# Latent heads' outputs made transposed, constant products in TensorE's waits, another split of the dispatched columns and 8 KB down pieces

**Trace summary.** The page is one execution under the profiler, slowest core; times in us unless marked ns, Lnnn a source line. Parts: engine busy times, 40 slices in busy tenths (PEclk is TensorE's granted clock), DMA queues, the critical chain, the costliest instruction groups (busy, mean ns, idle before and its releaser), DMA issues.

```text
span 873.7 us, 13507 instructions
## 1 busy us (share of the span) xinstructions
PE 815.7 (93%) x4686; PEld 457.1 (52%) x4686; DVE 316.8 (36%) x855; ACT 263.5 (30%) x616; POOL 58.7 (7%) x65
## 2 busy tenths in 40 slices
PE   4999989799999999998999989997999999999987
PEld 2445764565555555544444468555555555554443
DVE  1554851742222222223222558228322222222232
ACT  2212642323232232223310247223232322322230
POOL 0333000000000000000042210010000000000000
PEclk9999999899999999999999989998999999999999
DMA  9651000999999999999154400039899999999941
GB/s 336 227 195 47 13 1 1 407 354 419 416 418 417 417 418 417 417 419 395 66 183 166 144 14 2 1 126 420 349 417 417 417 417 419 416 418 418 412 159 49
DMA packets 55922, 243.81 MB, mean 279 GB/s; under 512 B 4048, under 2 KB 6736, under 8 KB 39248
## 3 DMA queue, kind: packets, MB, share of 16 engines
q1 hardware_dynamic: 55040, 242.35, 69.4%
q10 hardware_dynamic: 848, 1.03, 0.3%
HBM read 242.31 MB, written 1.05 MB: 279 GB/s over the span
## 4 chain that ended last, share of the span: by engine, by line
PE 73%; DVE 8%; SPq 6%; DMA 6%; issue 3%; ACT 2%; POOL 1%; DVEq 0%; ACTq 0%; POOLq 0%
PE PS L1799 19%; PE PS L1545 12%; PE PS L1831 10%; PE PS L1872 6%; PE PS L1711 6%; PE PS L1843 6%; PE PS L1517 5%; DMA ring<-in_w_up 5%; SPq L575 4%; PE PS L1767 2%; SPq L579 2%; PE PS L1553 1%; PE PS L1560 1%; SPq L522 1%; PE PS L1644 1%
## 5 line engine op out<-in xcount | busy, mean ns | idle before, releaser
L1799 PE MATMUL PS<-ring,aT 128*64 128x256 f32 x1984 | 225.5, 380 | 6.1 <-DMA ring<-in_w_up 6.1
L1799 PEld LDWEIGHTS PS<-ring,aT 128*64 128x64 f32 x1984 | 142.1, 137 | 106.6 <-issue 44.9
L1831 PE MATMUL PS<-ring,ocat 128*64 128x512 f32 x512 | 123.5, 604 | 0.0
L1545 PE MATMUL PS<-ring,aT 128*128 128x512 f32 (+1 forms) x256 | 109.5, 584 | 6.4 <-ACT aT L771 4.0
L1433 DVE TENSOR_TENSOR ocat<-ocat,PS 128x128 f32<-128x128 f32 x64 | 18.4, 288 | 209.1 <-ACT ocat L936 205.6
L1545 PEld LDWEIGHTS PS<-ring,aT 128*128 128x128 f32 x256 | 48.6, 194 | 64.5 <-issue 63.0
L932 ACT ACTIVATE ocat<-PS 128x256 f32<-128x256 f32 x64 | 24.6, 384 | 179.3 <-PE PS L1799 179.3
L1843 PE MATMUL PS<-pdt,tok 64*128 64x512 f32 x496 | 74.1, 417 | 1.1 <-DVE tok L1458 1.1
L926 ACT ACTIVATE pdt<-PS,aT 128x512 fp32r<-128x512 f32 x62 | 42.6, 688 | 104.4 <-PE PS L1831 104.4
L1872 PE MATMUL PS<-ring,aT 128*128 128x512 f32 x128 | 55.9, 593 | 2.6 <-DVE aT L1063 2.6
L1843 PEld LDWEIGHTS PS<-pdt,tok 64*128 64x128 f32 x496 | 41.9, 184 | 31.2 <-issue 23.1
(11 more groups left out here) (258 smaller groups left out, 785.5 us busy)
## 6 DMA issues: line engine op xcount, KB each, us to landing
ring<-in_w_gate SPq DMA_DIRECT2D x64, 1024.0 KB, 15.6
ring<-in_w_up SPq DMA_DIRECT2D x64, 1024.0 KB, 17.7
ring<-in_w_down SPq DMA_DIRECT2D x64, 1024.0 KB, 18.1
ring<-in_w_in SPq DMA_DIRECT2D x6, 2048.0 KB, 13.8
ring<-in_w_out SPq DMA_DIRECT2D x4, 2048.0 KB, 9.3
ring<-in_w_ple_gate SPq DMA_DIRECT2D x4, 2048.0 KB, 20.6
ring<-in_w_in SPq DMA_DIRECT2D x2, 1664.0 KB, 14.1
w_proj<-in_w_ple_proj SPq DMA_DIRECT2D x2, 1024.0 KB, 11.5
```

The costliest lines, as they stand in the source:

```text
L1545: ins = mm(PS[:, b, 0:n], aT[:, k, t * P:(t + 1) * P], w[:, k, :], start=(k == 0), stop=(k == KD - 1))
L1799: ins = mm(PS[half * BLK:(half + 1) * BLK, GU_BANK, 0:FF], xb, w[half][:, k, :], start=(k == 0), stop=(k == KD - 1))
L1831: ins = mm(PS[half * BLK:(half + 1) * BLK, bank_, :], hT[:, r % 2, k, :], w[:, k, half * CB:(half + 1) * CB], start=(k == 0), stop=(k == K ...
```

**Timings so far.**

- time, median of 3 runs: 877.45 us (874.59 to 877.58)
- the profiled execution: its own time, its span: 875.5 us, 873.7 us
- PE, DVE, ACT busy: 815.7, 316.8, 263.5 us
- 104 to 112 us (attention): PE, DVE busy: 7.61, 7.25 of 8 us
- 168 to 177 us (dispatch): PE, DVE busy; granted clock: 8.27, 8.02 of 9 us; 0.68
- 187 to 345 us (experts): PE busy: 157.5 of 158 us
- 345 to 395 us (last experts): PE busy; DMA: 47.09 of 50 us; 417 GB/s
- 402 to 410 us (before the gate): granted clock: 1.00

**Task.**

```python
h = x
for i in range(DEPTH):
    a = rms_norm(h, attn_norm[i])
    z = a @ w_in[i]
    c_q, c_kv, k_rope, dq, dk, dv = jnp.split(z, offsets, axis=-1)
    o_mla = mla_group(...)     # 8 heads: softmax(q k) v, v of 64 columns; output 512 columns
    o_diff = diff_group(...)   # 4 heads: map 0 - lambda * map 1, then rms_norm(o, subln); output 512 columns
    h = h + jnp.concatenate([o_mla, o_diff], axis=-1) @ w_out[i]
    m = rms_norm(h, ffn_norm[i])
    h = h + hierarchical_moe(m, ...)   # top-1 group of 4, top-2 of its 8 experts, width 256
    gate = jax.nn.sigmoid(rms_norm(h, ple_norm[i]) @ w_ple_gate[i])
    h = h + gate * (p[i] @ w_ple_proj[i])
return h
```

**Change tried.** Five things change.

- Latent heads: a pair of heads is multiplied so that the output comes with features on partitions and tokens along the row (`latent_values`), and the row sums are made by TensorE too, by a product with ones of the same shape; `output_pair` takes the reciprocal of a 128x256 tile of sums and multiplies it into `aT` directly. ScalarE no longer sums these rows.
- Differential heads: they are still made with tokens on partitions, then transposed by `turn_diff`, four transposes for each tile, and copied by one ScalarE instruction each. Their mean squares and their scaling come one pair of maps earlier. The output projection runs over k = 4 to 7 (differential), then 0 to 3, and waits for the last latent pair before k = 3. `w_out` is loaded in the matching row order.
- Dispatch: ScalarE copies the column groups 0, 1, 2, 3, 5 and VectorE 4, 6, 7, where each took four.
- Constant products (`spare`): two of 512 columns ahead of the positions' product and two behind it, one of 256 columns ahead of the gate's first transposes and one behind them.
- Down weights: the row order is changed so that a partition's 8 KB is one piece and not two of 4 KB; the hidden columns are transposed in the matching order.

The diff, without changes of stage counts and indices:

```diff
     for l in range(DEPTH):
         for j, v in ((0, attn_norm), (2, ffn_norm), (3, ple_norm)):
             gain[:, l, j] = v[l].reshape(P, KD)
-        for hd in range(DH):
-            gain[64 + 16 * hd:80 + 16 * hd, l, 1] = diff_subln[l].reshape(DV // KD, KD)
+        gain[:, l, 1, KD // 2:] = diff_subln[l][:, None]
         cq[:, 2 * l:2 * l + 2] = q_a_norm[l].reshape(P, 2)
         ckv[:, l] = kv_a_norm[l]
         for j, v in enumerate((mla_q_norm, mla_k_norm)):
...
 S_BANK = (4, 5, 6, 7)
 T_BANK = (2, 3)
 O_BANK = (0, 1)
+DT_BANK = (1, 5)
 DISP_BANK = (4, 6, 7, 0, 1, 2, 3, 6)
 PROJ_BANK = (6, 7, 0, 1)
+ACT_K, DVE_K = (0, 1, 2, 3, 5), (4, 6, 7)
 GU_BANK, H_BANK, Y_BANK, LAST_BANK = 4, 5, 6, 7
+NTH = {0: 0, 2: 1, 3: 2}
+OUT_K = (4, 5, 6, 7, 0, 1, 2, 3)
 class Stage:
...
                     dst = ring[:, s * SLOT:s * SLOT + 1024]
                 elif kind[:3] == "out" or kind[:4] == "gate":
                     c = int(kind[-1])
-                    w = w_out if kind[:3] == "out" else w_ple_gate
-                    src = w[layer].rearrange("(p k) n -> p k n", k=KD)[:, :, c * CB:(c + 1) * CB]
+                    w = w_out[layer].rearrange("(k p) n -> p k n", p=P) if kind[:3] == "out" else \
+                        w_ple_gate[layer].rearrange("(p k) n -> p k n", k=KD)
+                    src = w[:, :, c * CB:(c + 1) * CB]
                     dst = slots(item, KD, CB)
                 sp.dma_start(dst, src).then_inc(arrived[s], 16)
...
                     sp.dma_start(weights(r, part_), src.rearrange("o p n -> (o p) n")).then_inc(gu_arrived[r], 16)
             def load_down(layer, e, r):
-                src = w_down[layer].rearrange("g e (k p) d -> (g e) p k d", p=P)[ds(e, 1)]
-                sp.dma_start(weights(r, 2).rearrange("p (k d) -> p k d", k=KF),
-                             src.rearrange("o p k d -> (o p) k d")).then_inc(down_arrived[r], 16)
+                src = w_down[layer].rearrange("g e (p k) d -> (g e) p (k d)", k=KF)[ds(e, 1)]
+                sp.dma_start(weights(r, 2), src.rearrange("o p n -> (o p) n")).then_inc(down_arrived[r], 16)
             def block_over(done, it, r):
...
                         act.wait_ge(*s_T.at(l, m - 1))
                     kind, hd = (0, m) if m < MAPS else (1, m - MAPS)
                     b = S_BANK[m % 4]
+                    if m >= MAPS:
+                        act.activation(prb[:, m % 2, 0:P], PS[:, b, 0:P], ACT.Exp, bias=nbias[:, m, 0:1],
+                                       scale=qsc[:, kind, 0, 0, hd:hd + 1])
+                        act.activation(prb[:, m % 2, P:3 * P], PS[:, b, P:3 * P], ACT.Exp, bias=nbias[:, m, 1:2],
+                                       scale=qsc[:, kind, 0, 1, hd:hd + 1]).then_inc(s_exp.sem, 1)
+                        return
                     act.activation(prb[:, m % 2, 0:P], PS[:, b, 0:P], ACT.Exp, bias=nbias[:, m, 0:1],
                                    scale=qsc[:, kind, 0, 0, hd:hd + 1], accum_out=sums[:, m, 0:1])
                     act.activation(prb[:, m % 2, P:3 * P], PS[:, b, P:3 * P], ACT.Exp, bias=nbias[:, m, 1:2],
...
                     if m + 2 < 16:
                         softmax(m + 2)
                     act.wait_ge(*s_T.at(l, m + 2))
-                    if m >= 2:
+                    if m > MAPS:
+                        act.wait_ge(*s_OT.at(l, (m - MAPS) // 2))
+                    elif m >= 2:
                         act.wait_ge(*s_O.at(l, m))
                     act.activation(prT[:, 1, :], PS[:, T_BANK[1], 0:384], ACT.Copy).then_inc(s_Ts.sem, 1)
                     if m + 3 < 16:
                         softmax(m + 3)
-                    if m == MAPS + 2:
+                    if m == MAPS:
                         act.wait_ge(*s_od.at(l))
                         act.activation(junk.rearrange("p (t n) -> p t n", t=TT), ocat[:, :, 512:1024],
                                        ACT.Square).then_inc(s_junk.sem, 1)
                 for t in range(TT):
-                    evac(l, 1, t)
+                    act.wait_ge(*s_dT.at(l, t + 1))
+                    act.activation(aT[:, 4:8, t * P:(t + 1) * P], bank(DT_BANK[t]).rearrange("p (k t) -> p k t", k=4),
+                                   ACT.Copy, scale=g_in[:, l, 1, 4:5]).then_inc(s_dTc.sem, 1)
                 square(l, 1, 0)
                 square(l, 1, 1)
...
                 proj_copy(3)
                 act.activation(table[:, :], cst[:, C_G4:C_G4 + 1], ACT.Silu)
-                for k in range(1, KD, 2):
-                    if k == KD - 1:
+                for k in ACT_K:
+                    if k == ACT_K[-1]:
                         act.wait_ge(*s_ctl.at(l))
                         rounds_, before = round_counts(act)
                     act.wait_ge(*s_disp.at(l, k + 1))
...
                     link(red_(mx[:, m, 1:2], PS[:, b, P:3 * P], AX.X, ALU.max))
                     tt(nbias[:, m, :], mx[:, m, :], qsc[:, kind, 1, :, hd], ALU.mult).then_inc(s_nb.sem, 1)
+                def output_pair(m):
+                    c = (m - MAPS) // 2
+                    dve.wait_ge(*s_OT.at(l, c + 1))
+                    scale = rtmp[:, 0:SEQ]
+                    link(nc.vector.reciprocal(scale, PS[:, O_BANK[0], SEQ:2 * SEQ]))
+                    tt(aT[:, c, :], PS[:, O_BANK[0], 0:SEQ], scale, ALU.mult).then_inc(s_OTe.sem, 1)
                 def output(m):
                     dve.wait_ge(*s_O.at(l, m + 1))
                     link(nc.vector.reciprocal(rinv[:, m, :], sums[:, m, :]))
                     b = O_BANK[m % 2]
-                    if m < MAPS:
-                        src = bank(b).rearrange("p (t n) -> p t n", t=TT)[:, :, 0:DV]
-                        dst = ocat[:, :, 512 + DV * (m // 2):512 + DV * (m // 2 + 1)]
-                        w = rinv[:, m, :].unsqueeze(2).broadcast_to([P, TT, DV])
-                        if m % 2 == 0:
-                            tt(dst, src, w, ALU.mult).then_inc(s_Oe.sem, 1)
+                    src = bank(b).rearrange("p (t n) -> p t n", t=TT)[:, :, 0:DV]
+                    dst = ocat[:, :, 512 + DV * (m // 2):512 + DV * (m // 2 + 1)]
+                    w = rinv[:, m, :].unsqueeze(2).broadcast_to([P, TT, DV])
+                    if m % 2 == 0:
+                        tt(dst, src, w, ALU.mult).then_inc(s_Oe.sem, 1)
+                    else:
+                        link(ts(rinv[:, m, :], rinv[:, m, :], neglam[:, l:l + 1], None, ALU.mult))
+                        tmp = rtmp[:, 0:TT * DV].rearrange("p (t n) -> p t n", t=TT)
+                        tt(tmp, src, w, ALU.mult).then_inc(s_Oe.sem, 1)
+                        dve.wait_ge(*s_Oe.at(l, m + 1))
+                        ins = tt(dst, dst, tmp, ALU.add)
+                        if m == MAPS - 1:
+                            ins.then_inc(s_od.sem, 1)
                         else:
-                            link(ts(rinv[:, m, :], rinv[:, m, :], neglam[:, l:l + 1], None, ALU.mult))
-                            tmp = rtmp[:, 0:TT * DV].rearrange("p (t n) -> p t n", t=TT)
-                            tt(tmp, src, w, ALU.mult).then_inc(s_Oe.sem, 1)
-                            dve.wait_ge(*s_Oe.at(l, m + 1))
-                            ins = tt(dst, dst, tmp, ALU.add)
-                            if m == MAPS - 1:
-                                ins.then_inc(s_od.sem, 1)
-                            else:
-                                link(ins)
-                    else:
-                        hd = m - MAPS
-                        src = bank(b).rearrange("p (t n) -> p t n", t=TT)[:, :, 0:MV]
-                        tt(ocat[:, :, MV * hd:MV * (hd + 1)], src, rinv[:, m, :].unsqueeze(2).broadcast_to([P, TT, MV]),
-                           ALU.mult).then_inc(s_Oe.sem, 1)
+                            link(ins)
                 def sub_norm():
                     dve.wait_ge(*s_junk.at(l, 6))
...
                     dve.wait_ge(*s_hrs.at(l, 5))
                     o4 = ocat[:, :, 512:1024].rearrange("p t (h n) -> p t h n", h=DH)
                     r = odr[:, :].rearrange("p (t h) -> p t h", t=TT).unsqueeze(3).broadcast_to([P, TT, DH, DV])
-                    return tt(o4, o4, r, ALU.mult)
+                    tt(o4, o4, r, ALU.mult).then_inc(s_oc.sem, 1)
                 for j in range(4):
                     head_copy(j)
...
                 maximum(3)
                 for m in range(0, 16, 2):
                     dve.wait_ge(*s_T.at(l, m + 1))
-                    if m >= 2:
+                    if m > MAPS:
+                        dve.wait_ge(*s_OT.at(l, (m - MAPS) // 2))
+                    elif m >= 2:
                         dve.wait_ge(*s_O.at(l, m - 1))
                     cp(prT[:, 0, :], PS[:, T_BANK[0], 0:384]).then_inc(s_Tv.sem, 1)
                     if m + 4 < 16:
                         maximum(m + 4)
                         maximum(m + 5)
+                    if m == MAPS + 2:
+                        sub_norm()
                     if m == MAPS + 4:
-                        sub_norm()
```

(118 more changed lines are left out.)

**Effect.** Change in run time: +0.48%.

The changed kernel took 880.07 us (median of 8 runs, 877.53 to 882.35), the kernel before 876.23 us (median of 8, 872.59 to 877.58). The ratio is 1.0048, 95% interval 1.0029 to 1.0068: slower by about half a per cent.

What follows compares the result with a forecast made beforehand. The prediction took TensorE as busy for nearly the whole expert stage, the weight stream close behind, so savings ahead of it reach the end. Attention 3.8, dispatch 1 and down pieces 3 sum to 7.8 us less: 869.5 us, range 864 to 880.

Steps and rivals of the forecast that it cites:

- VectorE's work per pair of heads taken as unchanged: Latent heads: two multiplies (0.29 us) and two reciprocals (0.16) before, one multiply (0.43) and one reciprocal of 128x256 after, taken as equal.
- The rival: Latent heads: a reciprocal costing eight times a multiply per element adds 5.4 us per layer, about 879 us; chance one in three.
- The transposes saved at the end of attention: Before the output projection: latent half needs no transposes or scaling copies, four transposes stay; 1.9 us less per layer, 3.8 in all.
- Dispatch, net 0.5 us less per layer: At dispatch: a warm clock saves 1.6 us, VectorE's last column copy waits 1.1 us later for the last product.
- The constant products at the gate: At the gate: products of constants cost and bring nothing, since the clock there is full.
- The 8 KB pieces, 3 of 6.1 us: Expert stage: 8 KB down pieces quicken the weight stream a little and recover 3 of TensorE's 6.1 us waiting for weights.

**Why the prediction was wrong.**

The main cause of the measured outcome is the reciprocal of 128x256 row sums on VectorE. It took 1756 ns each, four times in each layer, three of them ahead of the output projection. With these reciprocals replaced by a multiply-add of the same shape (421 ns; the latent heads then stay undivided by their row sums), and nothing else changed, the kernel took 867.98 us and not 880.07, and its ratio to the kernel before was 0.993 (0.9908 to 0.9952) and not 1.0048. So the change as built is 4 us slower than the kernel before, and without the cost of this one operation it would be about 6 us faster (4 to 8 by the interval).

**The step that failed: VectorE's work per pair of heads taken as unchanged.** The sum set two multiplies of 0.29 us and two reciprocals of 0.16 us before against one multiply and one reciprocal of 256 elements after, and so priced the wide reciprocal like a multiply. That is 0.90 us before; after, it measured 1.76 + 0.42 = 2.18 us, 1.28 us more for each pair, in a stage where VectorE was busy 7.25 of 8 us. The only evidence for the price was the reciprocal of two elements, whose 0.16 us is nearly all fixed cost and shows nothing of the cost per element. From the two widths it is (1756 - 156)/254 = 6.3 ns per element, against 1.05 ns for a multiply: six times. With this term the forecast of 3.8 us gained at the end of attention became a loss: in the profiled executions the stretch from the first head transpose to the output projection was 2.4 us longer in the first layer and 1.7 us in the second.

**The rival named this mechanism, and was given too little weight.** The prediction's strongest way to the other side was a reciprocal that costs eight times a multiply per element, with one chance in three and a time of 879 us. The cost was six times and the time 880.07, just above the range of 864 to 880. The rival's own terms, 869.5 us and 5.4 us more in each of two layers, add up to 880.3 and not to 879, so that it lay outside the stated range. That 880.3 meets the measured time is partly luck: its cost per element was too high, and it had no lower clock, which the runs also have. The Trainium skill's page "VectorE: DVE Perf Modes" (section "Walkthrough: the 8-slice pipeline in each mode") says that the reciprocal is an iterated division with a repeat count of 8; the traces agree in direction, with 6.3 ns per element measured. The rival should have been the likeliest case, as no row spoke against it.

**The transposes saved at the end of attention: right in mechanism, too large.** The forecast was 1.9 us less in each layer, 3.8 in all. Without the reciprocals' cost, attention took 39.0 and 40.4 us in the two layers; the old attention, with the other changes kept, 40.1 and 41.6, all at a clock of 1.00. That is 1.1 and 1.2 us, and the output projection, whose first products no longer wait for scaling copies, is another 0.2 us shorter in each layer: 2.7 us in all. In time these two kernels differ by 6.0 us by the medians (873.99 and 867.98) and 6.6 by the ratios. The rest is put down to the clock by an estimate in the next paragraph.

**A second cost of the reciprocals that no step had: the clock.** VectorE's surplus explains 3.5 us in the first layer, where both kernels had a clock of 1.00, so about 7 of the 10 to 12 us that the reciprocals cost. In the profiled executions of three kernels with the reciprocals TensorE waited 3.0 us in the latent heads in each layer, and right behind that wait the granted clock fell to 0.50 in five of six layers, for about 3.4 us in four of them and 6.8 in one. In the kernel without them the longest such wait was 1.5 us, and the clock was 1.00 in both layers. All the recorded runs agree: the mean granted clock of a whole execution was 0.984 to 0.992 in the eight runs of the changed kernel and 0.993 to 0.995 in the seven without the reciprocals. In the runs of the kernel before, a mean of 0.992 goes with about 872.3 us and one of 0.986 with about 877.8, which makes some 0.9 us for each 0.001; by this estimate the clock is worth 5 to 6 us between the two kernels. The old attention is not free of such drops (in three of eight profiled layers, at 0.89 to 0.96 in the mean; its second layer took 44.1 us with one and 41.6 without), and by the same estimate they are most of what the new attention without reciprocals gains beyond its 2.7 us; no run here separates that.

**Dispatch, net 0.5 us less per layer: its two parts were right and a third was missing.** A warm clock was to save 1.6 us in each layer: with the constant products alone the 24 dispatch products took 6.25 us and not 8.26, the stretch from the output projection to the second expert block was 1.35 and 1.78 us shorter, and the kernel gained 0.33% (ratio 0.9967, 0.9946 to 0.9987), 2.9 us. The new split of the dispatched columns (five copied by ScalarE, three by VectorE) was to cost 1.1 us, as VectorE's last copy now waits for the last product: with the split and the 8 KB pieces alone TensorE's wait behind it rose from 1.65 to 2.63 us, 1.0 us. What was missing is that behind this longer wait the granted clock falls to 0.75 and 0.65 in the mean of the next block, which then took 5.2 and 6.1 us and not 3.63. Over the six profiled kernels with the split this block was slow in 11 of 12 layers (4.7 to 6.2 us), with 4 KB pieces as with 8 KB; in the two without it, it took 3.63 us in all four. The constant products at the gate cost and brought nothing, as forecast: from the end of the experts to the gate's first product it is 8.4 us with them and without them.

**The 8 KB pieces, 3 of 6.1 us: right, and slightly more.** The stream rose from about 418 to 422 GB/s. The expert stretch (second block to end of the experts, in the profiled executions) shows what that is worth once the lower clock in the second block is taken off, that is, what its 32 products take beyond 3.63 us:

| kernel | down pieces | transposes | stretch, two layers (us) | without the lower clock |
|---|---|---|---|---|
| before | 4 KB | plain | 215.29, 215.59 | 215.3, 215.6 |
| before, with the constant products | 4 KB | plain | 216.02, 215.53 | 216.0, 215.5 |
| changed, down weights as before | 4 KB | plain | 217.25, 217.41 | 215.3, 215.6 |
| changed | 8 KB | strided | 213.52, 216.23 | 213.5, 213.7 |
| changed, reciprocals left out | 8 KB | strided | 214.70, 215.30 | 213.6, 213.8 |
| changed, attention as before | 8 KB | strided | 215.66, 215.27 | 213.8, 214.1 |
| before, with the split and 8 KB pieces | 8 KB | strided | 215.22, 216.11 | 213.7, 213.6 |
| changed, stride in ScalarE's copy | 8 KB | plain | 215.26, 214.90 | 213.4, 213.7 |

The pieces are worth 1.8 us in each layer, 3.7 in both, and the stretch is the same with strided and with plain transposes. The matching order of the hidden columns does give the transposes a stride of two elements; their weight load takes 207 ns and not 142, and a block 6.89 us and not 6.81. But with plain transposes TensorE waits 3.4 us for weights, with strided ones 0.2, so that the shorter block only reaches the arrival of its weights sooner. The Trainium skill's page "SBUF — State Buffer" (section "Door 1: The DMA port swizzle (why `[64,N]` ≈ `[32,N]`)") says that reads with at least two hits in each 16-byte line keep full bandwidth, which a stride of two float32 elements gives; the measured weight load of 207 against 142 ns goes the other way, and the measurement decides. What took the gain away again is the lower clock in the second block, 2.6 us in the changed kernel's second layer.

**The sum.** In ratios to the kernel before, the old attention with all other changes is at 1.0005, the new attention without its reciprocals takes 6.6 us off, and the reciprocals add 10.3 us, which leads to the 1.0048 of the changed kernel. The constant products alone (-2.9 us) and the split with the 8 KB pieces alone (+0.9 us) make -2.0 us, where all three together measured +0.4 (0.9983 to 1.0026); the noise covers that difference. The forecast of 869.5 us lies near the 867.98 us of the kernel without the reciprocals' cost, but from other terms: the transposes gave less than forecast, the pieces more, and the clock, which the sum had only at the dispatch, both gave and took.

**What to carry to other kernels.**

A row of an operation at two elements prices its fixed cost only: when a change makes it wide, look for its cost per element before taking it as the price of its neighbours, above all on an engine that sets the pace. Taking a transpose and a copy out of the end of attention paid here; dividing at full width cost more than it gave. Whether a division kept to one value per row and folded into a multiply keeps the gain was not tried. When a balance of copies between two engines is changed, ask which engine's next chain another engine waits for; one more microsecond of TensorE's waiting there cost 1.5 to 2.5 more, by the clock. And a stage that waits for its weights hides a slower product: compare the length of the stage, not of the block.

**What the runs showed of the hardware.**

- VectorE's float32 reciprocal: 156 ns for 128x2 (from SBUF), 1756 ns for 128x256 (from PSUM), so 6.3 ns per element, where a multiply takes 1.05.
- The granted clock fell to 0.50, the lower of its two levels, behind some waits of TensorE: behind 3.0 us in the latent heads in five of six layers, behind 2.3 to 2.7 us for the table of places in eleven of twelve, and in none of four where that wait was 0.7 to 1.7 us. Of the changed kernel's two layers, with waits of 2.3 and 2.4 us, one kept the clock and one lost it (3.63 and 6.19 us for the same 32 products). So the length of the wait alone does not decide.
- With products of constants in TensorE's waits the clock was 1.00 through the dispatch in all twelve profiled layers that had them; without them it was 0.68 between 168 and 177 us. They were worth 0.33% by themselves.
- A transposed operand with a stride of two float32 elements costs TensorE's weight load 207 ns against 142; ScalarE reading the same stride from PSUM took 384 to 385 ns with and without it.
- Down weights in pieces of 8 KB for each partition and not two of 4 KB raised the stream from about 418 to 422 GB/s and shortened the expert stretch by 1.8 us in each layer.
